# A fused three-block fp32 model on one core: decay exponents and one convolution tap moved from VectorE to ScalarE

### Which function is being tuned?

```python
z, xbc, dt_raw = split(u @ w_in)
xbc = silu(dwconv_centred(xbc, conv_w, conv_b))          # 5 taps, per channel
xs, bm, cm = split(xbc)
dt = softplus(dt_raw + dt_bias);  a = -exp(a_log)        # a < 0, so la <= 0
# ssd_chunked, once forwards and once on the flipped sequence:
la = dt * a
a_cum = cumsum(la)                                       # within a chunk of 128
lower = tril(ones(128, 128))
lmat = exp(where(lower, a_cum[..., :, None] - a_cum[..., None, :], -inf))
cb = einsum('bclgn,bcsgn->bgcls', cc, bc)
y_diag = einsum('bgjcls,bcsgjp->bclgjp', cb * lmat, x * dt)
y_off = (cc . carried states) * exp(a_cum)
y = group_rmsnorm((y_fw + y_bw + xs * d_skip) * silu(z)) @ w_out
```

### What does the change do?

Three things, all in this mixer. The exponents: instead of two subtractions and a predicated copy on VectorE, ScalarE makes, for each direction and each chunk of 128 tokens, Relu(bias - sum) with the token's own sum as the bias, eight activations of 128x128 for a head, then one Exp with scale -1 over both directions (1024 columns). Where the exponent would be positive the Relu gives 0 and the Exp 1, and the masks of the B*C products clear those places. E and W become one tile of two halves, which VectorE multiplies in place. The Exp of the running sums now comes after it on ScalarE. The waits for the sums and for a free tile go with the work to ScalarE. The convolution: its middle tap with the bias becomes an Identity activation on ScalarE, read from PSUM, and VectorE adds the other four taps; each Silu except the last comes one projection later in ScalarE's queue.

```diff
-    M["pair"] = [(s(f"E{i}", [P, T])[:, :], s(f"W{i}", [P, T])[:, :]) for i in range(2)]
+    M["pair"] = [s(f"EW{i}", [P, 2, T])[:, :, :] for i in range(2)]
...
# mamba_tensor, outputs
-                mm(y[rows, sl], xd[0][:, k, hc], W[:, sl], start=True, stop=False)
-                m = mm(y[rows, sl], xd[1][:, k, hc], E[:, sl], start=False, stop=False)
+                mm(y[rows, sl], xd[0][:, k, hc], pair[:, 0, sl], start=True, stop=False)
+                m = mm(y[rows, sl], xd[1][:, k, hc], pair[:, 1, sl], start=False, stop=False)
...
# mamba_vector, conv
-        ve.wait_ge(*K.filled(key))
-        step(ts(dst, bank, tap[2], K.column("conv_b", tile), MUL, ADD))
+        ve.wait_ge(*K.at("m_middle_tap", key))
...
# mamba_vector, ssd
-        def decays(j):
-            n = 4 * g + j
-            (E, W), ce = M["pair"][n % 2], M["decayed"][n % 3]
-            ve.wait_ge(K.sem(f"m_sums{n % 3}_loaded"), 16 * (n // 3 + 1))
...
-            tt(chunked(E), chunked(ce[:, 0, :]), column_of(j, 0), SUB)
-            tt(chunked(W), chunked(ce[:, 1, :]), column_of(j, 1), SUB).then_inc(*K.inc("m_diff", (n, 0)))
-            ve.wait_ge(*K.at("m_diff", (n, 0)))
-            ve.e.copy_predicated(chunked(E), K.levels[:, len(SUB_LEVELS):, :].to_broadcast([P, NT, P]),
-                                 chunked(W)).then_inc(*K.inc("m_diff", (n, 1)))
-
         for d in range(2):
             which = GLA_SIDES[d]
-            if d == 1:
-                decays(0)
...
-            step(tt(W, E, cbs[0][:, :], MUL))
-            tt(E, E, cbs[1][:, :], MUL).then_inc(*K.inc("m_weighted", n))
+            tt(pair[:, 0, :], pair[:, 0, :], cbs[0][:, :], MUL)
+            tt(pair[:, 1, :], pair[:, 1, :], cbs[1][:, :], MUL).then_inc(*K.inc("m_weighted", n))
 
         for j in range(HEADS_PER_GROUP):
             weighted(j)
-            if j + 1 < HEADS_PER_GROUP:
-                decays(j + 1)
...
# mamba_scalar
+    def middle(key, tile, dst):
+        ac.wait_ge(*K.filled(key))
+        act(dst, K.bank(key), ACT.Identity, scale=K.column("conv_w", 2 * 32 + tile),
+            bias=K.column("conv_b", tile)).then_inc(*K.inc("m_middle_tap", key))
...
             if held:
-                silu(*held)
-            held = (name, dst)
-            yield
-        silu(*held)
+                if g >= 2:
+                    ac.wait_ge(*K.at("split_lo", (("m", g - 2), 1)))
+                middle(*held[-1])
+            if len(held) > 1:
+                silu(*held[-2])
+            held.append((name, tile, dst))
+            yield
+        middle(*held[3])
+        silu(*held[2])
+        silu(*held[3])
...
# mamba_scalar, ssd, decays(j)
             ac.wait_ge(K.sem(f"m_sums{n % 3}_loaded"), 16 * (n // 3 + 1))
-            ac.wait_ge(*K.at("m_diff", (n, 0)))
+            if n == 0:
+                ac.wait_ge(*K.emptied(("mt1",)))
+            if n >= 2:
+                ac.wait_ge(*(K.at("m_first_head", n - 2) if n % 2 == 0 else K.filled(("my", (n - 2) // 4, (n - 2) % 4 // 2))))
+            for d in range(2):
+                for k in range(NT):
+                    sl, col = slice(k * P, (k + 1) * P), row[d] + j
+                    m = act(pair[:, d, sl], ce[:, d, sl], ACT.Relu, scale=-1.0, bias=M["tok"][:, 1, k, col:col + 1])
+            m.then_inc(*K.inc("m_fall", n))
+            ac.wait_ge(*K.at("m_fall", n))
+            act(pair, pair, ACT.Exp, scale=-1.0).then_inc(*K.inc("m_exp", n))
             act(ce, ce, ACT.Exp).then_inc(*K.inc("m_decayed_exp", n))
-            ac.wait_ge(*K.at("m_diff", (n, 1)))
-            act(E, E, ACT.Exp).then_inc(*K.inc("m_exp", n))
```

More of the change, by code:

```diff
@@ L1495, in outputs @@
             n = 4 * g + j
-            (E, W), ce, key = M["pair"][n % 2], M["decayed"][n % 3], ("my", g, j // 2)
+            pair, ce, key = M["pair"][n % 2], M["decayed"][n % 3], ("my", g, j // 2)
             if j % 2 == 0:
@@ L1564, in mamba_vector @@
     acum, tok, H, xd, cbs = (M[n] for n in ("acum", "tok", "H", "xd", "cbs"))
-    dt_tok, ac_tok, dec_tok = (tok[:, i, :, :] for i in range(3))
+    dt_tok = tok[:, 0, :, :]
     def step(m):
@@ L1590, in project @@
             if held:
-                if g >= 2:
-                    ve.wait_ge(*K.at("split_lo", (("m", g - 2), 1)))
                 conv(*held)
@@ L1666, in heads @@
             return t.rearrange("p c (h q) -> p c h q", h=4)
-        def column_of(j, d):
-            return ac_tok[:, :, row[d] + j:row[d] + j + 1].to_broadcast([P, NT, P])
-        def decays(j):
-            n = 4 * g + j
-            (E, W), ce = M["pair"][n % 2], M["decayed"][n % 3]
-            ve.wait_ge(K.sem(f"m_sums{n % 3}_loaded"), 16 * (n // 3 + 1))
[L1675 to L1678, removed]
-            tt(chunked(E), chunked(ce[:, 0, :]), column_of(j, 0), SUB)
-            tt(chunked(W), chunked(ce[:, 1, :]), column_of(j, 1), SUB).then_inc(*K.inc("m_diff", (n, 0)))
-            ve.wait_ge(*K.at("m_diff", (n, 0)))
-            ve.e.copy_predicated(chunked(E), K.levels[:, len(SUB_LEVELS):, :].to_broadcast([P, NT, P]),
-                                 chunked(W)).then_inc(*K.inc("m_diff", (n, 1)))
         for d in range(2):
             which = GLA_SIDES[d]
-            if d == 1:
-                decays(0)
             yield
@@ L1709, in weighted @@
             n = 4 * g + j
-            E, W = M["pair"][n % 2]
+            pair = M["pair"][n % 2]
             ve.wait_ge(*K.at("m_exp", n))
             ve.wait_ge(*K.emptied(("mcb", g)))
-            step(tt(W, E, cbs[0][:, :], MUL))
-            tt(E, E, cbs[1][:, :], MUL).then_inc(*K.inc("m_weighted", n))
+            tt(pair[:, 0, :], pair[:, 0, :], cbs[0][:, :], MUL)
+            tt(pair[:, 1, :], pair[:, 1, :], cbs[1][:, :], MUL).then_inc(*K.inc("m_weighted", n))
         for j in range(HEADS_PER_GROUP):
             weighted(j)
-            if j + 1 < HEADS_PER_GROUP:
-                decays(j + 1)
             yield
@@ L1763, in mamba_scalar, with silu @@
     K.enter(ac, "ffn0")
-    def silu(key, dst):
+    def middle(key, tile, dst):
+        ac.wait_ge(*K.filled(key))
+        act(dst, K.bank(key), ACT.Identity, scale=K.column("conv_w", 2 * 32 + tile),
+            bias=K.column("conv_b", tile)).then_inc(*K.inc("m_middle_tap", key))
+    def silu(key, tile, dst):
         ac.wait_ge(*K.emptied(key))
@@ L1769, in project @@
     def project(g):
-        sd, held = M["side"][g % 2], None
-        for (key, c0, name), dst in zip(m_projections(g), (sd["x"][:, 0, :], sd["x"][:, 1, :], sd["B"][:, :],
-                                                           sd["C"][:, :])):
+        sd, held = M["side"][g % 2], []
+        for (key, c0, name), tile, dst in zip(m_projections(g), (2 * g, 2 * g + 1, 16 + g, 24 + g),
+                                              (sd["x"][:, 0, :], sd["x"][:, 1, :], sd["B"][:, :], sd["C"][:, :])):
             if c0 == 0:
@@ L1799, in ssd @@
     def ssd(g):
+        row = M["row"](g)
         if g:
@@ L1808, in decays @@
             n = 4 * g + j
-            (E, W), ce = M["pair"][n % 2], M["decayed"][n % 3]
+            pair, ce = M["pair"][n % 2], M["decayed"][n % 3]
             ac.wait_ge(K.sem(f"m_sums{n % 3}_loaded"), 16 * (n // 3 + 1))
-            ac.wait_ge(*K.at("m_diff", (n, 0)))
+            if n == 0:
[9 more added lines that the diff above has]
+            act(pair, pair, ACT.Exp, scale=-1.0).then_inc(*K.inc("m_exp", n))
             act(ce, ce, ACT.Exp).then_inc(*K.inc("m_decayed_exp", n))
-            ac.wait_ge(*K.at("m_diff", (n, 1)))
-            act(E, E, ACT.Exp).then_inc(*K.inc("m_exp", n))
         yield
```

### Where does the old version spend its time?

One profiled execution on the slowest core, in us unless ns is written; L12 is line 12 of the kernel. 1 busy time (PEld: TensorE's weight loads), 2 busy tenths in 40 slices (PEclk: granted clock), 3 DMA queues, 4 the chain that ended last, 5 costly groups with the idle time before them and its releaser, 6 DMA issues.

```text
span 4183.9 us, 40779 instructions
## 1 busy us (share of the span) xinstructions
PE 3707.2 (89%) x16710; PEld 2934.5 (70%) x16710; DVE 2249.3 (54%) x3204; ACT 1356.2 (32%) x1801; POOL 1209.7 (29%) x361
## 2 busy tenths in 40 slices
PE   6888688998698988899999999998799888999998
PEld 4777567776577767688777677886576555776886
DVE  4777658776789988433355434333435985132112
ACT  3555421222333333322234423223332322333221
POOL 0000023342344434244323343443131001343442
PEclk9999798998899999999999999999998998999999
DMA  2111033432222222122211122222120001222221
GB/s 111 51 51 51 21 121 111 160 141 77 77 77 82 90 71 76 61 101 91 86 61 51 51 91 81 91 101 77 69 81 22 14 29 41 101 91 71 100 92 59
DMA packets 56377, 322.18 MB, mean 77 GB/s; under 512 B 5584, under 2 KB 7808, under 8 KB 21248
## 3 DMA queue, kind: packets, MB, share of 16 engines
q1 hardware_dynamic: 56192, 319.57, 21.7%
HBM read 315.21 MB, written 4.34 MB: 76 GB/s over the span
## 4 chain that ended last, share of the span: by engine, by line
PE 65%; DVE 26%; ACT 6%; issue 3%; DMA 1%; POOL 0%; SPq 0%; DVEq 0%; ACTq 0%
PE banks L524 17%; PE banks L526 17%; PE banks L525 17%; DVE mod_sums L1160 4%; PE banks L582 3%; DVE c_acc L2930 3%; DVE work L632 1%; ACT work L296 1%; DVE u_lo L559 1%; ACT L294 1%; ACT gla_ex L296 1%; DVE m_xs L1732 1%; PE banks L2188 1%; PE banks L2815 1%; PE banks L2814 1%
## 5 line engine op out<-in xcount | busy, mean ns | idle before, releaser
L503 POOL TENSOR_TENSOR w_lo<-stage,w_hi 128x2048 fp32r<-128x2048 f32 (+2 forms) x243 | 1071.0, 4408 | 2522.6 <-ACT w_hi L296 2522.6
L524 PE MATMUL banks<-u_hi,w_hi 128*128 128x512 f32 x2888 | 1160.2, 402 | 66.5 <-DVE u_lo L559 64.1
L525 PE MATMUL banks<-u_lo,w_hi 128*128 128x512 f32 x2888 | 1143.0, 396 | 0.0
L526 PE MATMUL banks<-u_hi,w_lo 128*128 128x512 f32 x2888 | 1140.5, 395 | 0.0
L524 PEld LDWEIGHTS banks<-u_hi,w_hi 128*128 128x128 f32 x2888 | 552.8, 191 | 211.2 <-issue 72.0
L296 ACT ACTIVATE w_hi<-stage 128x2048 fp32r<-128x2048 f32 (+2 forms) x267 | 485.4, 1818 | 534.8 <-PE banks L526 524.9
L526 PEld LDWEIGHTS banks<-u_hi,w_lo 128*128 128x128 f32 x2888 | 552.2, 191 | 119.9 <-issue 0.8
L525 PEld LDWEIGHTS banks<-u_lo,w_hi 128*128 128x128 f32 x2888 | 553.5, 192 | 111.5 <-issue 0.5
L657 DVE TENSOR_TENSOR x<-x,banks 128x512 f32<-128x512 f32 x240 | 159.4, 684 | 307.8 <-PE banks L526 307.8
L582 PE MATMUL banks<-work,cf 128*128 128x512 f32 (+1 forms) x286 | 143.3, 646 | 90.4 <-ACT work L296 88.3
L524 PE MATMUL banks<-ffn_h_hi,w_hi 128*128 128x512 f32 x528 | 210.7, 399 | 0.0
(11 more groups left out here) (386 smaller groups left out, 5532.1 us busy)
## 6 DMA issues: line engine op xcount, KB each, us to landing
stage<-weights SPq DMA_DIRECT2D x247, 1024.0 KB, 4.8
mod_w<-mod_weights SPq DMA_DIRECT2D x24, 1024.0 KB, 4.9
m_decayed<-running_sums SPq DMA_DIRECT2D x32, 512.0 KB, 5.0
stage<-weights SPq DMA_DIRECT2D x10, 256.0 KB, 3.0
stage<-weights SPq DMA_DIRECT2D x8, 288.0 KB, 3.1
x<-x_t SPq DMA_DIRECT2D x1, 2048.0 KB, 8.8
x_saved<-x SPq DMA_DIRECT2D x1, 2048.0 KB, 6.2
x<-x_saved SPq DMA_DIRECT2D x1, 2048.0 KB, 8.1
```

The lines of the kernel that those rows point to most:

```text
L503: q.e.tensor_tensor(K.w_lo[:, b, 0:n], K.stage[:, st, 0:n], K.w_hi[:, b, 0:n].bitcast(F32), SUB).then_inc(*K.inc(name, s))
L524: pe.e.matmul(dst, hi, X.hi[:, k, xs], start=k == 0, stop=False)
L525: pe.e.matmul(dst, hi, X.lo[:, k, xs], start=False, stop=False)
L526: m = pe.e.matmul(dst, lo, X.hi[:, k, xs], start=False, stop=k == w.kt - 1)
```

### What were the times without the change?

| what | value |
|---|---|
| time, median of 3 | 4185.06 us (4183.87 to 4193.22) |
| the profiled execution | 4185.26 us, span 4183.9 us |
| TensorE matmul busy | 3707.2 us, 89% |
| VectorE busy | 2249.3 us, 54% |
| ScalarE busy | 1356.2 us, 32% |
| GpSimd busy | 1209.7 us, 29% |
| granted TensorE clock, mean | 0.938 |

### Faster or slower?

The kernel needs nearly the same time, 0.15% less.

| kernel | median us | ratio to before | 95% interval |
|---|---|---|---|
| before | 4185.03 | | |
| changed | 4181.64 | 0.9985 | 0.9978 to 0.9992 |

The medians are 3.4 us apart, 0.08%. The ratio of the table, with its interval, goes by the means of the 20 runs, 4187.7 and 4181.5 us; seven of the 20 runs of the kernel before took 4190 to 4197 us, which the median does not feel, so the ratio shows 0.15%. The profiled execution after took 4184.34 us, the slowest of its 20 runs, with a span of 4183.0 us.

A forecast was written before the change was run, and what follows sets the result against it. TensorE was taken to bound middle groups for most of their 76 us, VectorE the set-up and group 0. Gains of 2 us in middle groups, 4 in set-up, 3 in group 0 made 9 us: 4176 us, range 4162 to 4188.

The forecast's parts named there:

- What bounds the middle groups: Middle groups: TensorE bounds most of the 76 us; VectorE holds it up about 5 us ahead of the first head's outputs.
- The holds: Middle groups: both GpSimd multiplications meet VectorE work between 1252 and 1260 us; a second hold of about 2 us cancels the gain.
- ScalarE's time for a head: ScalarE in middle groups: eight short activations of 0.2 to 0.3 us apiece, some 4 us a head, with room for it.
- Set-up and group 0: Start of the mixer: set-up 4 us faster, as four middle taps leave VectorE; group 0, bound by VectorE, 3 us faster.
- the table order: Set-up: counted, without a size of its own, within the 4 us gain along with four middle taps of 0.8 us.
- The last group: Last group of the mixer: no gain forecast.
- The stated way to the slower side: Doubled holds cost 1 us net in seven groups, middle tap waits 1.5 us at group ends: 4194 us; slower had 0.09.

### Why was the prediction right in its direction and too large in its sum?

The main cause of the small gain: moved to ScalarE, the exponents no longer wait for VectorE, so ScalarE finishes the second head of a group early, and GpSimd's multiplication for that head falls on VectorE's weighting of the first head, for which TensorE is waiting. That weighting took 2.83 us instead of 0.68. With nothing changed but this one multiplication made to start after the weighting, the kernel took 4165.9 us against 4181.6, and TensorE's wait ahead of the first head fell from 6.0 to 3.8 us a group.

**What bounds the middle groups.** The prediction said TensorE for most of a period, and VectorE only ahead of the first head's outputs, about 5 us a group. That held. Over the six middle periods (from the output split of group 0 to that of group 6) VectorE's busy time fell from 411.7 to 338.9 us, 12 us a group, and the period did not shorten. With the second head's multiplication held back, TensorE's wait fell by 2.2 us a group and the period by 2.8 (465.2 to 448.6 us over the six); the rest is TensorE's matmul busy time, 410.8 us over the six periods in the changed kernel and 407.3 with the multiplication held back.

**The holds.** The prediction said that GpSimd's two multiplications would fall between 1252 and 1260 us, on the states, the scaled x and the first weighting, and cancel most of the 2.0 us taken off. The mechanism was right, its size was not. The multiplications ran at 1248.8 to 1251.2 and 1253.2 to 1256.3 us, in a group that began 4.3 us earlier than before; they held an operation of the states and the first weighting, while the scaled x took 1.22 us as before. The prediction counted one extra hold of about 2 us against a gain of 2.0, and put the middle groups at 0.3 us faster each, which leaves 1.7 us for that hold. In the trace of a middle group the two holds are 2.62 - 0.42 = 2.20 us and 2.83 - 0.68 = 2.15 us, 4.35 together; in the kernel before there was one of 2.01 - 0.43 = 1.58 us. That is 2.77 us added against 2.0 removed, 0.8 us slower, and the six periods measured 76.7 us each before and 77.5 after: +4.8 us in all. The term was wrong in sign, by 1.1 us a group: 0.6 us because the hold that was there before was taken as unchanged and grew, the rest because the added one was 2.15 us and not 1.7. The first grew because of when the two start: the first multiplication used to begin 0.8 us ahead of the state's operation that it stretched, now the two begin together and nearly the whole 2.4 us is added.

**ScalarE's time for a head.** "0.2 to 0.3 us apiece" and "some 4 us a head" were close: eight short activations took 2.43 us, the head 4.4 us. ScalarE had the room, as predicted: over the six middle periods it was busy 248.0 of 465.2 us.

```profile
L296 ACT ACTIVATE m_EW<-m_decayed,m_tok 128x128 f32<-128x128 f32 x192 | 58.7, 388 | 41.9 <-PE banks L1513 41.9
```

That row of the changed kernel, over the six middle periods, gives 388 ns for one; eight end to end would be 3.1 us and took 2.43, so neighbours overlap by about 0.09 us, and one every 0.3 us is the price. The Trainium skill, page "ScalarE: Activation LUTs", section "What ACT_TABLE_LOAD costs", gives about 280 ns + 0.833 ns per element where the bias is a pointer, an estimate of 387 ns for 128 elements, and an overlap of about 93 ns: the trace agrees with both, 388 ns and (8 x 388 - 2430) / 7 = 96 ns.

**Set-up and group 0.** Forecast 4 us for the set-up and 3 for group 0, 7 us; measured 5.4 us, from TensorE's entry into the mixer (it resumes at about 1024 us) to the split of group 0's output. The division was wrong. TensorE's waits in the set-up, for the rows of the set-up and for B and C, fell by 2.4 us (28.3 to 25.9), those for the heads of group 0 by 5.1 us (10.0 to 4.9), and its matmul busy time in the stretch rose by 2.1 us (105.2 to 107.4), a term that the sum did not have. That term comes in once, with either part of the change: with the exponents moved alone TensorE's idle time in the stretch fell by 5.1 us and its matmul busy time rose by 2.2, 2.9 us shorter in all; with the tap moved alone idle time fell by 1.8 us and matmul busy time rose by 2.2, 0.4 us longer. So the tap alone gained nothing there, while on top of the exponents it was worth 2.5 us (144.4 to 142.0). Why the matmuls took longer in total in all three was not looked into. The part of the 4 us that was put down to the table order was never measured alone.

**The last group.** Forecast no change, measured 2.5 us shorter (52.5 to 49.9). Its third and fourth heads lie close together, as no projections stand between them. Before, TensorE waited 5.41 us for the last head's weighting at 1670.22 us, and that weighting was itself stretched to 2.42 us by GpSimd's multiplication; in the changed kernel it took 0.69 us, and TensorE waited 3.50 us at 1666.80, for the multiplication. How much of the 1.9 us is the hold and how much the exponents was not separated. The last head's weighting before, in the changed kernel, and the row in the changed kernel's waits of the last group (total us, times, longest):

```profile
1667.02 2.42 DVE L1713 TENSOR_TENSOR m_W<-m_E,m_cb_f 128x512 f32<-128x512 f32 x1 [0.93 <-ACT m_E L296]
1663.16 0.69 DVE L1691 TENSOR_TENSOR m_EW<-m_EW,m_cb_f 128x512 f32<-128x512 f32 x1 [3.21 <-ACT m_EW L296]
```

```profile
PE banks L1510 <- POOL m_decayed L1875: 3.5, 1, 3.5
```

**The stated way to the slower side**, 4194 us, had the doubled holds cost 1 us more than they free in each of seven groups, and the middle tap wait in ScalarE's queue at the group ends for another 1.5 us. It came true in one half: the holds did cost about 1 us more than they freed in a middle group (0.8 us). The other half did not, as the middle tap at the group ends cost nothing (76.7 us a period with the tap alone, as before), and the gain at the two ends of the mixer outweighed both. Its arithmetic left those ends out: with the 1.5 us taken once, 4185 + 7 + 1.5 is 4194 only without the 7 us that the prediction's own sum takes off for set-up and group 0.

The sum was 9 us, the measured gain 3.4: middle groups 2 us faster forecast and 4.8 slower measured, the ends 7 us forecast and 7.9 measured. The larger chance, 0.48, was on faster by over 0.2%, and that did not come. Two smaller differences between the traces lie outside the mixer. The entry came 0.8 us earlier in the changed kernel's trace, ahead of any changed instruction. And by the starts of the same VectorE instructions the changed kernel's trace was 4.1 to 4.6 us ahead from the end of the mixer to 3300 us and 0.9 us from 3500 us on, so some 3.4 us were lost again in unchanged code of the third block; between 3400 and 3450 us the granted clock was 0.76 in this trace and 0.86 in that of before. It was 0.86 with the exponents alone and 0.93 with the tap alone, but 0.74 in both traces with a multiplication held back. The changed kernel's trace is of the slowest of 20 executions; what set the clock there was not looked into.

**The port between VectorE and GpSimd.** In the mixer of every kernel here, a VectorE operation with both inputs in SBUF, the on-chip working memory, that starts while GpSimd multiplies ends only after GpSimd's (2.62, 2.83 us against 0.42, 0.68). One with an input in PSUM, TensorE's result memory, is not held: the state's addition in the kernel before took 0.42 us inside GpSimd's multiplication of 1255.17 to 1257.70 us, and one add to x took 0.69 us alone with GpSimd idle, where four under a busy GpSimd took 2.47 us, no more than 0.69 apiece. The addition before, and the lone add in the changed kernel:

```profile
1255.51 0.42 DVE L1701 TENSOR_TENSOR m_H<-m_H,banks 128x256 f32<-128x256 f32 x1
1263.97 0.69 DVE L657 TENSOR_TENSOR x<-x,banks 128x512 f32<-128x512 f32 x1 [0.96 <-PE banks L526]
```

The Trainium skill, page "SBUF — State Buffer", section "Who interferes with whom", says that a VectorE instruction with two SBUF inputs contends with a GpSimd instruction that reads SBUF, and that issue order decides which one blocks. The traces agree on both: GpSimd's own multiplication took 3.13 us instead of 2.40 when VectorE's scaling of x (m_xd_b, two SBUF inputs) had started 0.3 us ahead of it.

### What carries over to other kernels?

An operation that is moved off a busy engine also takes its waits along: what it used to pace now runs ahead. Ask which later work comes earlier through that, on which engine it lands, and what it meets there; here a multiplication whose result TensorE took up only 11.8 us after it was done (1256.3 to 1268.1 us) landed on the one operation that TensorE waited for, and a single wait that put it behind was worth 15.7 us, over four times the change itself. In a sum, a gain on the chain and a hold on the chain must each be read from their own rows, and a hold counts from where the two operations begin, not as a fixed price.

### What was not expected of the hardware?

How far a held VectorE operation is stretched went with when the two began: the same 128x256 operation took 0.42 us free, 2.01 us when GpSimd's multiplication had begun 0.8 us earlier, and 2.62 us when it began 0.06 us earlier. The other surprise is the size of the drift in untouched code: about 3.4 us of one profiled execution went where the granted clock was 0.76 instead of 0.86 over 50 us, as much as the whole measured gain. Closer to the change, TensorE's matmul busy time moved by 2 to 4 us though its own work was not changed: from 105.2 to 107.4 us in the stretch up to the split of group 0's output, and from 410.8 to 407.1 us over the six middle periods when three multiplications were held back, there with a granted clock of 0.95 instead of 0.94.
